# Last expert of a two-layer decoder trunk: the half step's turn placed among step three's down units, the last two down units and the tail by column half

### Which function is being tuned?

```python
def swiglu(h, w_gate_up, w_down, d_ff):
    gu = h @ w_gate_up
    return (jax.nn.silu(gu[..., :d_ff]) * gu[..., d_ff:]) @ w_down

def moe_swiglu(h, router_w, exp_w_gate_up, exp_w_down):
    ...
    for e in range(N_EXPERTS):                 # 8, D_FF_EXPERT = 3584
        y = y + combine[..., e:e + 1] * swiglu(h, exp_w_gate_up[e], exp_w_down[e], D_FF_EXPERT)
...
        x = x + moe_swiglu(h, router_w[j], exp_w_gate_up[j], exp_w_down[j])
    return rms_norm(x, final_norm)             # x * rsqrt(mean(x * x) + 1e-6) * gain, rows of 1024
```

### What was edited?

In the last expert TensorE turns the half step's activations after two of step three's four down units. The last two down units are done for the first 512 columns and then for the second, each half with a semaphore of its own, and the output's parts lie in the unused half of the tiles of the turned activations. VectorE makes the turned activations' low part ahead of `add_tokens(2)`. In the tail, x is updated in four pieces with the column half outside, ScalarE squares each piece (the mean of the first half enters as the root's bias), the gain multiply is done by column half, and four transfers of 256 KB write the output.

```diff
@@ -191,7 +191,7 @@
         e_silu = sb_at("expert_silu", [P, E_STEP], F32, E0 + 43008)
         e_act = sb_at("expert_act", [P, E_STEP], F32, E0 + 47104)
         e_aT = [mT[h][:, :, 0:P] for h in range(2)]
-        y_s = [mT[h][:, 0:4, :].rearrange("p a b -> p (a b)") for h in range(2)]
+        y_s = [[mT[a][:, 4 * h:4 * h + 4, P:2 * P] for h in range(2)] for a in range(2)]
         final_gain = sb_at("final_gain", [P, D], F32, E0 + 38912)
         out_sb = sb_at("out_sb", [P, TB, D], F32, E0 + 14336)
         assert E0 + 51200 <= 229368, E0
@@ -256,6 +256,7 @@
         ids_ready, slots_written, rows_loaded = sem("ids_ready"), sem("slots_written"), sem("rows_loaded")
         y_written, y_gathered = sem("y_written"), sem("y_gathered")
         scattered, x_final = sem("scattered"), sem("x_final")
+        e_y_made, tail_squares, tail_scale = sem("expert_y_made"), sem("tail_squares"), sem("tail_scale")
 
 
         def tiles(ap, k0, nk, c0, w):
@@ -400,9 +401,11 @@
             down_rows(sp.snap(rounds * (NE * E_UNITS) + (U_EXP - 2)), U_EXP + E_UNITS - 2, NE - 1, 12, 2)
 
             for b in range(TB):
-                sp.wait_ge(normed, 5 + b)
-                sp.dma_start(out[0, b * P:(b + 1) * P, :], out_sb[:, b, :]).then_inc(out_written, 16)
-            sp.wait_ge(out_written, 16 * TB)
+                for h in range(2):
+                    cols = slice(h * 512, (h + 1) * 512)
+                    sp.wait_ge(normed, 5 + 2 * b + h)
+                    sp.dma_start(out[0, b * P:(b + 1) * P, cols], out_sb[:, b, cols]).then_inc(out_written, 16)
+            sp.wait_ge(out_written, 16 * 2 * TB)
 
 
         @block.gpsimd
@@ -884,16 +887,28 @@
                                  e_act[:, h * 512 + i * P:h * 512 + (i + 1) * P], ident[:])
                     ins.then_inc(e_turned, 1)
 
-            def expert_down(n, m, units, first, last):
+            def expert_down(n, m, units, first, last, k0=0):
 
                 for i in range(units):
                     u = unit(n + i, 2, D, m)
                     for k in range(2):
                         for h in range(2):
-                            ins = passes(bank[DOWN_BANKS[h]][:], [a[:, 2 * i + k, :] for a in e_aT],
+                            ins = passes(bank[DOWN_BANKS[h]][:], [a[:, k0 + 2 * i + k, :] for a in e_aT],
                                          [a[:, k, h * 512:(h + 1) * 512] for a in u],
                                          first and i == 0 and k == 0, last and i == units - 1 and k == 1)
                     ins.then_inc(weights_used, 1)
+
+            def last_down(n, m):
+
+
+                us = [unit(n + i, 2, D, m) for i in range(2)]
+                for h in range(2):
+                    for i in range(2):
+                        for k in range(2):
+                            ins = passes(bank[DOWN_BANKS[h]][:], [a[:, 2 * i + k, :] for a in e_aT],
+                                         [a[:, k, h * 512:(h + 1) * 512] for a in us[i]],
+                                         False, i == 1 and k == 1)
+                    ins.then_inc(e_y_made, 1)
 
             def gather_first():
 
@@ -948,27 +963,30 @@
                 pe.wait_ge(e_lo, done + 3)
                 if not last:
                     turn_rows(t + 1)
-                expert_down(U_STEP + 28, m, 4, False, False)
                 if not last:
+                    expert_down(U_STEP + 28, m, 4, False, False)
                     pe.wait_ge(e_silu_ready, done + 4)
                     expert_gate_up(GATE_BANKS, U_STEP + 32, m, 1 - par, True, t + 2)
+                    pe.wait_ge(e_act_ready, done + 4)
+                    expert_turn(False)
+                    expert_gate_up(UP_BANKS, U_STEP + 36, m, 1 - par)
+                    pe.wait_ge(e_lo, done + 4)
+                    expert_down(U_STEP + 40, m, 2, False, True)
+                    return
+
+                expert_down(U_STEP + 28, m, 2, False, False)
                 pe.wait_ge(e_act_ready, done + 4)
                 expert_turn(False)
-                if not last:
-                    expert_gate_up(UP_BANKS, U_STEP + 36, m, 1 - par)
+                expert_down(U_STEP + 30, m, 2, False, False, 4)
                 pe.wait_ge(e_lo, done + 4)
-                expert_down(U_STEP + (32 if last else 40), m, 2, False, True)
-                if not last:
-                    return
+                last_down(U_STEP + 32, m)
                 pe.wait_ge(pickT_ready, 1)
                 for h in range(2):
                     pe.wait_ge(e_y_lo, h + 1)
                     for b in range(TB):
-                        o = bank[SCATTER_BANKS[2 * h + b]]
-                        mm(o[:], pickT[:, b * P:(b + 1) * P], y_s[0][:, h * 512:(h + 1) * 512],
-                           start=True, stop=False)
-                        ins = mm(o[:], pickT[:, b * P:(b + 1) * P], y_s[1][:, h * 512:(h + 1) * 512],
-                                 start=False, stop=True)
+                        o = bank[SCATTER_BANKS[2 * h + b]][:].rearrange("p (a b) -> p a b", a=4)
+                        mm(o, pickT[:, b * P:(b + 1) * P], y_s[0][h], start=True, stop=False)
+                        ins = mm(o, pickT[:, b * P:(b + 1) * P], y_s[1][h], start=False, stop=True)
                         ins.then_inc(scattered, 1)
 
             gather_first()
@@ -1328,9 +1346,10 @@
                     act.wait_ge(pick_turned, 1)
                     A(pickT[:], bank[GATE_BANKS[1]][:, 0:TOK], ACT.Copy).then_inc(pickT_ready, 1)
                     down_hi(turns + 7, False)
-                    act.wait_ge(weights_used, used + (U_EXP + E_UNITS))
                     for h in range(2):
-                        A(y_s[0][:, h * 512:(h + 1) * 512], bank[DOWN_BANKS[h]][:], ACT.Copy).then_inc(e_y_hi, 1)
+                        act.wait_ge(e_y_made, h + 1)
+                        A(y_s[0][h], bank[DOWN_BANKS[h]][:].rearrange("p (a b) -> p a b", a=4),
+                          ACT.Copy).then_inc(e_y_hi, 1)
                     return
                 gathered_hi(t + 2, 1 - par)
                 splits(n + 8, 4, m)
@@ -1362,10 +1381,16 @@
             expert(act.snap(final + 1), 1, True)
 
             nc.scalar.preload_act_table(ACT.Sqrt)
-            for b in range(TB):
-                act.wait_ge(x_final, 5 + b)
-                then(A(xn[:, b, :], x[:, b, :], ACT.Square, accum_out=stats[:, 10 + b:11 + b]))
-                root(10 + b, 1)
+            for h in range(2):
+                for b in range(TB):
+                    act.wait_ge(x_final, 5 + 2 * h + b)
+                    A(xn[:, b, h * 512:(h + 1) * 512], x[:, b, h * 512:(h + 1) * 512], ACT.Square,
+                      accum_out=stats[:, 10 + 2 * h + b:11 + 2 * h + b]).then_inc(tail_squares, 1)
+                    if h == 1:
+                        act.wait_ge(tail_scale, 1)
+                        act.wait_ge(tail_squares, 3 + b)
+                        A(stats[:, 12 + b:13 + b], stats[:, 12 + b:13 + b], ACT.Sqrt, bias=stats[:, 10 + b:11 + b],
+                          scale=1.0 / D).then_inc(root_ready, 1)
 
 
         @block.vector
@@ -1862,8 +1887,8 @@
             def output_lo(h):
 
                 dve.wait_ge(e_y_hi, h + 1)
-                V.tensor_tensor(y_s[1][:, h * 512:(h + 1) * 512], bank[DOWN_BANKS[h]][:],
-                                y_s[0][:, h * 512:(h + 1) * 512].bitcast(F32), SUB).then_inc(e_y_lo, 1)
+                V.tensor_tensor(y_s[1][h], bank[DOWN_BANKS[h]][:].rearrange("p (a b) -> p a b", a=4),
+                                y_s[0][h].bitcast(F32), SUB).then_inc(e_y_lo, 1)
 
             def split_whole(n, m):
 
@@ -1909,8 +1934,8 @@
                 activate(used + (n + 4), done + 4, False)
                 if last:
                     splits(n + 8, 2, m)
+                    down_lo(turns + 7, False)
                     add_tokens(2)
-                    down_lo(turns + 7, False)
                     add_tokens(3)
                     output_lo(0)
                     output_lo(1)
@@ -1947,20 +1972,23 @@
             expert(final, 0, False)
             expert(dve.snap(final + 1), 1, True)
 
-            for b in range(TB):
-                for h in range(2):
+            dve.wait_ge(x_final, 4)
+            for h in range(2):
+                for b in range(TB):
                     dve.wait_ge(scattered, 2 * h + b + 1)
-                    dve.wait_ge(x_final, 4)
                     xo = x[:, b, h * 512:(h + 1) * 512]
-                    ins = V.scalar_tensor_tensor(xo, bank[SCATTER_BANKS[2 * h + b]][:], gate_now[:, b:b + 1], xo,
-                                                 MUL, ADD)
-                ins.then_inc(x_final, 1)
+                    V.scalar_tensor_tensor(xo, bank[SCATTER_BANKS[2 * h + b]][:], gate_now[:, b:b + 1], xo,
+                                           MUL, ADD).then_inc(x_final, 1)
+            dve.wait_ge(tail_squares, 2)
```

(9 more changed lines are left out.)

### Where does the old version spend its time?

How to read it: one execution, slowest core, us unless ns; L and a number is a source line. 1 busy time by engine, 2 the same in 40 slices (tenths; PEclk the granted TensorE clock), 3 DMA queues, 4 the chain that set the end, 5 groups by cost and what they waited for, 6 DMA issues and landing times.

```text
span 1447.7 us, 19327 instructions
## 1 busy us (share of the span) xinstructions
PE 1392.4 (96%) x7107; PEld 1169.5 (81%) x7107; DVE 1117.5 (77%) x922; ACT 969.5 (67%) x1213; POOL 33.9 (2%) x61
## 2 busy tenths in 40 slices
PE   6999999999998999999999999999999999999996
PEld 5886799998867888888778888878888878888785
DVE  5555654545677789888979888988888988898796
ACT  6554644334546678677867777777777777877683
POOL 2000200000000100000000000000000000000100
PEclk9999999999999999999999999999999999999998
DMA  8550775555503999999999999999999999999992
GB/s 295 162 187 33 285 267 175 195 180 174 174 30 116 379 391 353 381 395 372 361 372 383 359 379 399 368 379 383 378 360 394 385 353 381 397 361 382 402 389 95
DMA packets 147225, 441.73 MB, mean 305 GB/s; under 512 B 7264, under 2 KB 33968, under 8 KB 147152
## 3 DMA queue, kind: packets, MB, share of 16 engines
q1 hardware_dynamic: 142192, 423.22, 78.9%
q0 software_dynamic: 4672, 16.42, 2.9%
q10 hardware_dynamic: 288, 1.05, 0.2%
HBM read 425.45 MB, written 15.20 MB: 304 GB/s over the span
## 4 chain that ended last, share of the span: by engine, by line
PE 84%; DVE 5%; DMA 5%; ACT 3%; issue 3%; SPq 0%; DVEq 0%; ACTq 0%
PE bank L497 26%; PE bank L499 26%; PE bank L498 26%; DMA weights_raw<-in_exp_w_down 3%; DMA weights_raw<-in_exp_w_gate_up 1%; PE bank L883 1%; DVE weights_lo L1871 1%; ACT weights_hi L997 1%; DMA weights_raw<-in_w_in_a 1%; ACT mem_probs L1069 1%; PE bank L913 1%; ACT swa_scores L1246 0%; DVE mT_lo L1857 0%; PE bank L517 0%; DVE swa_scores L1678 0%
## 5 line engine op out<-in xcount | busy, mean ns | idle before, releaser
L997 ACT ACTIVATE weights_hi<-weights_raw 128x1024 fp32r<-128x1024 f32 (+1 forms) x796 | 793.5, 1054 | 283.4 <-DMA weights_raw<-in_exp_w_gate_up 180.2
L1871 DVE TENSOR_TENSOR weights_lo<-weights_raw,weights_hi 128x2048 fp32r<-128x2048 f32 x328 | 744.5, 2290 | 105.8 <-ACT weights_hi L997 104.6
L497 PE MATMUL bank<-weights_hi,hT_hi 128*128 128x512 f32 (+2 forms) x1024 | 399.9, 391 | 13.4 <-DVE weights_lo L1381 4.7
L499 PE MATMUL bank<-weights_lo,hT_hi 128*128 128x512 f32 (+2 forms) x1024 | 396.1, 387 | 0.0
L498 PE MATMUL bank<-weights_hi,hT_lo 128*128 128x512 f32 (+2 forms) x1024 | 396.0, 387 | 0.0
L497 PE MATMUL bank<-weights_hi,mT_hi 128*128 128x512 f32 (+1 forms) x632 | 245.3, 388 | 4.4 <-DVE mT_lo L1857 2.9
L498 PE MATMUL bank<-weights_hi,mT_lo 128*128 128x512 f32 (+1 forms) x632 | 243.4, 385 | 0.0
L499 PE MATMUL bank<-weights_lo,mT_hi 128*128 128x512 f32 (+1 forms) x632 | 243.3, 385 | 0.0
L497 PEld LDWEIGHTS bank<-weights_hi,hT_hi 128*128 128x128 f32 x1024 | 192.7, 188 | 54.3 <-issue 9.8
L499 PEld LDWEIGHTS bank<-weights_lo,hT_hi 128*128 128x128 f32 x1024 | 192.7, 188 | 39.2
L498 PEld LDWEIGHTS bank<-weights_hi,hT_lo 128*128 128x128 f32 x1024 | 192.9, 188 | 37.6
(11 more groups left out here) (280 smaller groups left out, 726.0 us busy)
## 6 DMA issues: line engine op xcount, KB each, us to landing
weights_raw<-in_exp_w_gate_up SPq DMA_DIRECT2D x224, 1024.0 KB, 6.0
weights_raw<-in_exp_w_down SPq DMA_DIRECT2D x112, 1024.0 KB, 6.4
weights_raw<-in_ffn_w_gate_up SPq DMA_DIRECT2D x22, 1024.0 KB, 5.1
weights_raw<-in_ffn_w_down SPq DMA_DIRECT2D x11, 1024.0 KB, 4.9
weights_raw<-in_w_in_a SPq DMA_DIRECT2D x9, 1024.0 KB, 7.7
weights_raw<-in_w_out SPq DMA_DIRECT2D x8, 1024.0 KB, 4.9
slots<-zeros POOLq DMA_DIRECT2D x16, 512.0 KB, 13.0
weights_raw<-in_w_in_b SPq DMA_DIRECT2D x6, 1024.0 KB, 5.0
```

What stands on the lines that cost most here:

```text
L497: mm(psum, st[0], mv[0], start=first, stop=False)
L499: return mm(psum, st[0], mv[1], start=False, stop=last)
L997: A(whi[n % RING][:, half], raw[n % RING][:, half], ACT.Copy).then_inc(weights_hi, 1)
L1871: V.tensor_tensor(wlo[n % RING][:], raw[n % RING][:], whi[n % RING][:].bitcast(F32), SUB).then_inc(weights_lo, 1)
```

### How fast was the old version?

| what | before |
|---|---|
| median of 3 runs | 1452.27 us (1448.09 to 1453.08) |
| the profiled execution: its time, its span | 1449.35 us, 1447.7 us |
| TensorE, VectorE, ScalarE busy | 96%, 77%, 67% |
| half step's turn on TensorE (L883, four transposes) | 1425.38 to 1425.98 |
| ScalarE's high part of the last weight unit | 1422.67 to 1424.68 |
| ScalarE's copy of the turned activations (L1301) | 1426.02 to 1426.62 |
| TensorE, 1433.00 to 1436.50 | granted clock 1.00, matmuls 0.23 us apart |
| last down matmul ends | 1436.25 |
| output's high part (L1333, two halves), first scatter matmul | 1436.28 to 1437.36, 1437.75 |
| ScalarE's two squares of 128x1024 (L1367) | from 1440.22 and 1441.57, 1.05 us each |
| last multiply by the gain (L1962) | 1443.36 to 1444.64 |

### Faster or slower?

The changed kernel takes 1446.08 us (median of 5 runs, 1444.18 to 1447.47) against 1451.87 us for the kernel before (5 runs, 1448.09 to 1453.08). The medians are 5.8 us apart. That is a real gain of about a third of a per cent.

What follows compares the result with a forecast made beforehand. Where the change acts, TensorE was taken as the limit but for two gaps. Terms 1.1 + 0.6 + 0.3 = 2.0 us surely, 3.8 us with the clock, near 3.1 us expected, against 1452.27 us; forecast 1448.8 us, range 1445.0 to 1451.8.

Steps and rivals of the forecast that it cites:

- Without the token block ahead, TensorE starts 1.1 us earlier: At the last down units: VectorE's low half ends near 1427.7, TensorE starts near 1427.8, 1.1 us gained, gap about 1.8 us.
- The last weights arrive as before: At the last weight unit: the early turn leaves its arrival unchanged, so VectorE still finishes its low half at 1427.00.
- more than the early turn can add: At TensorE's wait before the last down units: the 1.1 us from moving the token block exceeds what turning earlier can bring.
- If the clock then stays up, 1.8 us; a little over one half: In the last down matmuls: at a held clock nine matmuls save 0.2 us each, 1.8 us; chance a little over one half.
- 0.6 us less from the last down matmul, 0.3 for the transfer: In the tail: work by column half saves 0.6 us to the end, the smaller last transfer 0.3 us.
- The way to slower: TensorE at the lower clock through all 24 down and 8 scatter matmuls: some 4.5 us more, 1455 us; slower by over 0.5% 0.02.

### Why was the prediction right, and which steps of it missed?

Times are counted from one instruction that comes before everything the change touches, TensorE's transposes of the pick matrix; from there to the end the kernel took 39.2 us before and 34.4 us after. The main cause of the gain is the wait of TensorE ahead of the last two down units. It ended sooner for two reasons: VectorE made the activations' low part, which TensorE waited for, ahead of a block of other work, and the last 1 MB of weights was ready earlier. The wait fell from 2.95 to 0.66 us, those units started 1.9 us earlier, and their 24 matmuls ran at a granted clock of 1.00 (2.4 GHz). Before, the clock behind the wait was 0.57 on the mean of four microseconds, most of that at half speed (1.2 GHz); its staying up saved another 1.6 us. That is 3.5 of 4.8 us. The other 1.3 us lie behind the last down matmul.

**Size and sign.** The forecast was 1448.8 us (1445.0 to 1451.8), from a sum that gave a gain of about 3.1 us, too small for half a per cent. Measured were 1446.08 us and a ratio of 0.9966 (0.9949 to 0.9982), about 4.9 us. (From the 1452.27 us that the forecast started at, a gain of 3.1 us is 1449.2 us; 1448.8 us is 3.5 us less.) The sign was right, and so was a gain below half a per cent (the far end of the interval is 0.51%). The sum was short by 1.7 us of the trace's 4.8: 0.8 for weights that came earlier, 0.5 because the clock's gain was entered with a chance of little over one half, and 0.4 behind the last down matmul, mostly in the transfer. The range, 6.8 us wide, is over twice the gain, so the time inside it says little of the steps.

**"Without the token block ahead, TensorE starts 1.1 us earlier": right for that part.** VectorE used to add a block of other experts' rows (1.28 us) before it made the low part that TensorE waited for. With these two instructions exchanged in the old kernel and nothing else, the last down units started 1.24 us earlier.

**"The last weights arrive as before" and "more than the early turn can add": the step that failed.** The early turn was taken to bring nothing beyond what the order brings. With the early turn alone in the old kernel, the last down units started 1.07 us earlier, although the token block still stood in front, and VectorE's work on the last weights began earlier by the same 1.07 us. The last 1 MB of weights landed 7.2 us after its issue instead of 8.2. In all three traces with the late turn a 16 KB instruction packet fell into that transfer and it took 8.1 to 8.2 us; in all five with the early turn the packet came in the weights' last 0.5 us or later, and it took 6.7 to 7.2 us. With the whole change the landing took 1.5 us less, but the transfer was issued 0.7 us later in that trace, so the weights were ready 0.8 us earlier. With the 1.1 us of the order that is the 1.9 us of the earlier start. (The wait itself fell by 0.4 us more, to 0.66 and not to the 1.8 us predicted, because TensorE came to it that much later, held up mostly at the turn.) In the three slow transfers the first of the late weight packets starts within 0.02 us of the instruction packet's end, which speaks for that packet as the cause. It remains an inference from eight traces: no run moved the packet alone.

**"If the clock then stays up, 1.8 us; a little over one half": right, mis-sized by 0.2.** The clock stayed up and the 24 matmuls took 5.73 instead of 7.32 us. Either half of the change does this alone: with VectorE's order alone the gap was 1.64 us, with the early turn alone 1.88 us, and the granted clock behind both was 1.00. Each alone leaves 36.4 to 36.5 us of the 39.2; both contain the whole 1.6 us of the clock, so their gains don't add. With the late turn in the changed kernel the gap was 1.97 us, the clock behind it 0.59, and the 24 matmuls took 7.36 us. Why the clock held behind 1.88 us and fell behind 1.97 us isn't shown; these are single traces and don't say how safe such a gap is.

**"0.6 us less from the last down matmul, 0.3 for the transfer": 0.9 predicted, 1.3 measured.** From the last down matmul to the end of the last multiply the kernel took 8.39 us before and 7.71 after, 0.7 us less, near the 0.6. It is the net of two things: with the last down units back in row-block order the part behind them grew by 1.04 us, while with the tail put back the last multiply ended 0.32 us sooner. The under-sized term was the transfer: from the last multiply to the end it took 2.45 us with 256 KB instead of 3.07 us with 512 KB, 0.62 us less instead of 0.3. The tail by column half gives 0.30 us net.

**The way to slower,** a lower clock through all of the last matmuls, did not come; in every trace the clock came back within the 24 down matmuls or was never lost.

**What stays open:** which engine's instructions the 16 KB packet carried, and why the early turn moved it. The shares rest on one trace of each kernel. Kernels with the same code up to the last down units started them up to 0.66 us apart, so shares of that size are not resolved. The times don't order the partial versions (their medians lie between 1446.3 and 1451.0 us, with intervals that overlap). The exchanged order alone (ratio 0.9987, 0.9968 to 1.0007) and the early turn alone (0.9984, 0.9961 to 1.0007) are not even shown to be faster by their times, and the changed kernel with the old tail (0.9956) is not shown to be slower than the whole change.

### What carries over to other kernels?

Ahead of a wait of TensorE, look at what stands directly before the releasing instruction on its engine: work that nobody waits for yet belongs behind it, and here one exchanged pair was worth 2.8 us in the trace, over half of it through the clock (by the times alone, 1.9 us with an interval that includes none). When two edits shorten the same wait, don't add their gains: alone they gave 2.8 and 2.65 us, together 3.5, since the 1.6 us of the clock can be saved only once. When profiles of two executions are compared for an effect of a few microseconds, count from an instruction ahead of the change, since the part that is the same in both differed here by up to 7 us.

### What did the runs show of the hardware?

- An instruction packet of 16 KB took 1.0 to 1.2 us on a DMA engine. In the three traces where it started among the packets of the last two weight units, the last unit landed 8.1 to 8.2 us after its issue, with a few 4 KB packets left over that start where the instruction packet ends; in the five where it started in their last 0.5 us or later it was 6.7 to 7.2 us.
- The granted clock held at 1.00 behind TensorE gaps of 0.39 to 1.88 us (six traces) and fell to 0.57 and 0.59 behind gaps of 2.95 and 1.97 us.
- An output transfer of 256 KB landed 2.1 us after its issue, one of 512 KB 2.7 us after. The Trainium skill (DMA: Bandwidth & Descriptors, Anatomy of one DMA — SWDGE (gpsimd) path) gives, for transfers issued by GpSimd, a fixed part and one of bytes over 436 GB/s. An estimate from that rate is 0.6 us less for 256 KB less. These transfers are issued by SyncE, and the traces agree with the 0.6 us.
